# Delta net's triangular inverse: first levels in 32x32 blocks instead of 64x64

**Profile.** How to read it: one execution, slowest core, us unless ns; L and a number is a source line. 1 busy time by engine, 2 the same in 40 slices (tenths; PEclk the granted TensorE clock), 3 DMA queues, 4 the chain that set the end, 5 groups by cost and what they waited for, 6 DMA issues and landing times.

```text
span 1932.6 us, 25141 instructions
## 1 busy us (share of the span) xinstructions
PE 1866.4 (97%) x10216; PEld 1114.5 (58%) x10216; DVE 911.5 (47%) x1596; ACT 582.1 (30%) x861; POOL 108.3 (6%) x120
## 2 busy tenths in 40 slices
PE   7999999999999999999999999999999999999998
PEld 4777875333333333333333333687888887878886
DVE  5764465233323332332332323586675455566544
ACT  3445441111111111111111111554434343555432
POOL 1530000000000000000000000030410000000000
PEclk9999999999999999999999999999999999999999
DMA  7352389999999999999999999542145454436452
GB/s 248 136 211 100 129 303 372 423 433 431 427 432 433 431 428 433 434 430 430 431 434 431 431 427 428 190 164 99 59 147 188 163 208 169 158 131 240 153 202 82
DMA packets 93475, 560.33 MB, mean 290 GB/s; under 512 B 3536, under 2 KB 9040, under 8 KB 79568
## 3 DMA queue, kind: packets, MB, share of 16 engines
q1 hardware_dynamic: 90432, 551.60, 70.5%
q10 hardware_dynamic: 2960, 7.53, 1.2%
HBM read 558.08 MB, written 1.05 MB: 289 GB/s over the span
## 4 chain that ended last, share of the span: by engine, by line
PE 66%; DMA 18%; DVE 7%; POOL 4%; ACT 3%; issue 2%; SPq 0%; ACTq 0%; POOLq 0%; DVEq 0%
PE ps L1321 14%; DMA ring<-in_w_gate_up_dram 10%; PE ps L971 10%; PE ps L972 10%; PE ps L973 10%; PE ps L1358 8%; DMA arena<-in_w_gate_up_dram 8%; PE ps L1251 2%; PE ps L1263 2%; POOL small L908 2%; DVE arena L2900 1%; PE ps L1590 1%; PE ps L1340 1%; POOL small L905 1%; PE ps L1467 1%
## 5 line engine op out<-in xcount | busy, mean ns | idle before, releaser
L1321 PE MATMUL ps<-ring,arena 128*64 128x512 f32 x1216 | 277.0, 610 | 11.8 <-DMA ring<-in_w_gate_up_dram 11.8
L2754 DVE TENSOR_SCALAR arena<-ps 128x512 f32<-128x512 f32 x32 | 22.1, 692 | 515.9 <-PE ps L1321 515.9
L2303 DVE TENSOR_TENSOR split_w<-ring,split_w 128x1024 fp32r<-128x1024 f32 (+2 forms) x176 | 204.0, 1205 | 82.1 <-ACT split_w L2097 81.6
L971 PE MATMUL ps<-split_w,act_parts 128*128 128x512 f32 (+1 forms) x544 | 209.7, 386 | 2.0 <-issue 1.0
L973 PE MATMUL ps<-split_w,act_parts 128*128 128x512 f32 (+1 forms) x544 | 205.6, 378 | 0.0
L972 PE MATMUL ps<-split_w,act_parts 128*128 128x512 f32 (+1 forms) x544 | 205.2, 377 | 0.0
L2097 ACT ACTIVATE split_w<-ring 128x1024 fp32r<-128x1024 f32 (+2 forms) x176 | 171.7, 1033 | 109.7 <-PE ps L973 109.7
L1321 PE MATMUL ps<-arena 128*64 128x512 f32 x832 | 189.4, 608 | 10.3 <-DMA arena<-in_w_gate_up_dram 10.0
L1321 PEld LDWEIGHTS ps<-ring,arena 128*64 128x64 f32 x1216 | 86.7, 140 | 190.1 <-issue 169.8
L1979 ACT ACTIVATE arena<-arena 128x512 f32<-128x512 f32 x32 | 20.2, 630 | 456.6 <-DVE arena L2754 456.6
L1358 PE MATMUL ps<-ring,arena 128*64 128x512 f32 x640 | 141.7, 595 | 0.1
(11 more groups left out here) (384 smaller groups left out, 2756.2 us busy)
## 6 DMA issues: line engine op xcount, KB each, us to landing
ring<-in_w_gate_up_dram SPq DMA_DIRECT2D x34, 4096.0 KB, 37.0
arena<-in_w_gate_up_dram SPq DMA_DIRECT2D x22, 4096.0 KB, 37.0
ring<-in_w_down_rows_dram SPq DMA_DIRECT2D x17, 4096.0 KB, 39.0
ring<-in_f_w_dram SPq DMA_DIRECT2D x28, 2048.0 KB, 8.2
arena<-in_w_down_rows_dram SPq DMA_DIRECT2D x11, 4096.0 KB, 38.9
ring<-in_w_in_dram SPq DMA_DIRECT2D x14, 2048.0 KB, 8.5
arena<-in_w_gate_up_dram SPq DMA_DIRECT2D x8, 2048.0 KB, 15.7
ring<-in_w_gate_up_dram SPq DMA_DIRECT2D x8, 2048.0 KB, 16.7
```

Of the source, the lines that this page charges most:

```text
L971: pe.matmul(dst, lh, rh, start=start, stop=False)
L1321: mm = pe.matmul(ps[half, bank, :], xeT[:, 2 * c + j, :], w[:, j, col:col + 512], start=False, stop=(c == 3 and j == 1), skip_group_check= ...
L2303: dve.tensor_tensor(part_place(load, 1, k, n)[:, s_, :], raw_place(load, k, n)[:, s_, :], part_place(load, 0, k, n)[:, s_, :], ALU.subtract)\
L2754: dve.tensor_scalar(gate_c, ps[:, 1, :], 7.0, None, ALU.min).then_inc(m_clipped, 1)
```

**Starting point.**

| | before |
|---|---|
| time, median of 3 executions | 1933.04 us (1931.62 to 1933.71) |
| span of the profiled execution | 1932.6 us |
| TensorE busy | 1866.4 us (97%), 10216 matmuls |
| VectorE busy | 911.5 us (47%) |
| ScalarE busy | 582.1 us (30%) |
| GpSimd busy | 108.3 us (6%) |

**Reference program.**

```python
def chunk_gated_delta_rule(q, k, v, g, beta):
    bsz, nh, seq, dk = q.shape
    dv = v.shape[-1]
    c = GDN_CHUNK
    n = seq // c
    q = q.astype(F32).reshape(bsz, nh, n, c, dk)
    k = k.astype(F32).reshape(bsz, nh, n, c, dk)
    v = v.astype(F32).reshape(bsz, nh, n, c, dv)
    gc = jnp.cumsum(g.reshape(bsz, nh, n, c), -1)
    beta = beta.reshape(bsz, nh, n, c)
    tril = jnp.tril(jnp.ones((c, c), bool))
    tril_strict = jnp.tril(jnp.ones((c, c), bool), -1)
    diff = gc[..., :, None] - gc[..., None, :]
    decay = jnp.where(tril, jnp.exp(jnp.where(tril, diff, 0.0)), 0.0)
    k_beta = k * beta[..., None]
    v_beta = v * beta[..., None]
    low = jnp.where(tril_strict, jnp.einsum('bhncd,bhnsd->bhncs', k_beta, k) * decay, 0.0)
    rhs = jnp.concatenate([v_beta, k_beta * jnp.exp(gc)[..., None]], -1)
    sol = lax.linalg.triangular_solve(low, rhs, left_side=True, lower=True, unit_diagonal=True)
    u, w = sol[..., :dv], sol[..., dv:]
    attn_intra = jnp.where(tril, jnp.einsum('bhncd,bhnsd->bhncs', q, k) * decay, 0.0)
    q_dec = q * jnp.exp(gc)[..., None]
    k_dec = k * jnp.exp(gc[..., -1:] - gc)[..., None]
    chunk_decay = jnp.exp(gc[..., -1])

    ...
```

**Modification.** Levels 1 to 4 are now done in 32x32 blocks: a step has 16 matmuls of 32x32 for each product in place of 8 of 64x64, with four blocks along the diagonal of the array. The level from 32 to 64 becomes four steps with 32x32 products between the blocks, and the join of the 64-blocks stays, so the steps are 16 + 4 + 4 = 24 as before. X and its transpose lie side by side (`both_32`) and one VectorE operation of 128x256 updates both. GpSimd makes all 16 masked copies (`level_ct`) ahead, each 128x128, and then splits the low halves of the first output weight load, which VectorE did. ScalarE copies the 32x32 diagonal blocks out of `LT` (four copies for each group), casts the first load's parts at steps 3, 6, 9 and 12, and copies X into 64-wide form. The second load's casts and low halves move behind the loop, among the products with the inverse and the gating. The full inverse `XT` is filled by VectorE with a masked 128x512 operation, not by GpSimd. The last turn of X (`left_turn(3)`) moves into the loop, behind the third `left_product`, and the last multiplication of z with its gain moves from step 3 to behind the loop.

```diff
     levels = []
-    for l in range(6):
+    for l in range(5):
         b = 1 << l
-        i, j = t[None, 0:64], t[:, None] % 64
+        i, j = t[None, 0:32], t[:, None] % 32
         levels.append((i // (2 * b) == j // (2 * b)) & (i % (2 * b) >= b) & (j % (2 * b) < b))
-    levels += [t[None, 0:64] == t[:, None] % 64, np.zeros((P, 7 * 64))]
+    levels += [t[None, 0:32] == t[:, None] % 32, t[:, None] // 32 == np.arange(32)[None, :]]
     causal = np.where(t[:, None] >= t[None, :], 0.0, NEG)
     late = np.concatenate([1.0 * l for l in levels] + [np.zeros((P, P)), causal, tiled(back)], 1)
     f = lambda a: np.ascontiguousarray(a, np.float32)
...
     events += [("pair", 0), ("v_turn", 2), ("z", 0), ("v_turn", 3)]
     for group in range(1, 4):
         events += [("pair", group), ("left_turn", group - 1), ("z", group)]
-    return events + [("left_turn", 3)]
+    return events
 
 
 GDN_TIMELINE = gdn_timeline()
 
 FIRST_XT = [1, 3, 5, 7]
 FIRST_X = [2, 4, 6, 8]
-GDN_SPLITS = {5 + 8 * i + 2 * q: (LOAD_GDN_OUT + i, q) for i in range(2) for q in range(4)}
+GDN_CASTS = {3 + 3 * q: (LOAD_GDN_OUT, q) for q in range(4)}
+POOL_PARTS = 4
+STEPS_32, STEPS_64 = 16, 20
+STEPS = 24
 PRE_QUARTERS = 4 * (PRE_LOADS - FULL_LOADS)
 PRE_HIGHS = 12
...
         vb = area(6144, 4, 512)
         k_dec, k_beta = area(8192, 2, 512), area(9216, 2, 512)
         o_gdn = area(8192, NT, D)
-        X_64, XT_64 = area(10240, 4, 256), area(11264, 4, 256)
+        both_32, X_64 = area(10240, 4, 2, 128), area(11264, 4, 256)
+        X_32, XT_32 = both_32[:, :, 0], both_32[:, :, 1]
         XT, LT = area(12288, 4, 512), area(15872, 4, 512)
-        LT_64 = area(13312, 4, 256)
+        level_ct, LT_32 = area(17920, 4, 4, 128), area(19968, 4, 128)
         act_high, act_low = act_parts[:, 0], act_parts[:, 1]
         conv = area(10240, 2, S)
         unit_sq, unit = area(10752, 512), area(11264, 2, 512)
         decay = area(14336, 2, 512)
-        level_ct, left = area(2048, 2, 256), area(2560, 2, 256)
+        left = area(2560, 2, 256)
         U0, w1T = area(2048, 2, 512), area(3072, 2, 512)
         state, U1 = area(10240, 2, 512), area(11264, 2, 512)
...
                 c = unit_ss[:, 4 * (n % 2):4 * (n % 2) + 4]
                 power(c, 4, 1.0, EPS, un_scale)
             pool.wait_ge(late_in, 16)
-            by_64 = lambda ap: ap.rearrange("p (h n) -> p h n", n=64)
-            for n in range(20):
-                level, group = n // 4 + 1, n % 4
-                pool.wait_ge(gd_lt, group + 1)
-                if n < 2:
-                    pool.wait_ge(gd_lt, 4)
-                else:
-                    pool.wait_ge(iv_t1, n - 1)
-                pool.tensor_tensor(by_64(level_ct[:, n % 2]), by_64(LT_64[:, group]),
-                                   levels[:, level, None, :].broadcast_to([P, 4, 64]), ALU.mult)\
-                    .then_inc(iv_ct, 1)
-            pool.wait_ge(iv_ct, 20)
+            by_32 = lambda ap: ap.rearrange("p (h n) -> p h n", n=32)
+            pool.wait_ge(un_back, 8)
+            pool.wait_ge(gd_diff, 1)
+            pool.memset(X_64[0:64], 0.0).then_inc(iv_ct, 1)
             for group in range(4):
-                pool.wait_ge(iv_x, 8 + 16 + group + 1)
-                full = XT[:, group].rearrange("p (h n) -> p h n", n=P)
-                pool.tensor_copy(full[0:64, :, 0:64], by_64(XT_64[0:64, group]))
-                pool.tensor_copy(full[64:P, :, 64:P], by_64(XT_64[64:P, group]))
-                pool.memset(full[64:P, :, 0:64], 0.0).then_inc(iv_ct, 1)
+                pool.wait_ge(gd_e, 2 * group + 2)
+                for level in range(1, L_LEVELS):
+                    pool.tensor_tensor(by_32(level_ct[:, group, level - 1]), by_32(LT_32[:, group]),
+                                       levels[:, level, None, :].broadcast_to([P, 4, 32]), ALU.mult)\
+                        .then_inc(iv_ct, 1)
+            for q in range(POOL_PARTS):
+                load, s_ = LOAD_GDN_OUT, slice(2 * q, 2 * q + 2)
+                pool.wait_ge(pre_cast, PRE_QUARTERS + parts_done(load, q))
+                pool.tensor_tensor(part_place(load, 1, KD, 512)[:, s_, :],
+                                   raw_place(load, KD, 512)[:, s_, :],
+                                   part_place(load, 0, KD, 512)[:, s_, :], ALU.subtract)\
+                    .then_inc(pool_split, 1)
 
             def ln_scales(i):
                 pool.wait_ge(ln_square, i + 1)
...
             def split_wait(load, k, kn):
 
                 part_, inside = divmod(k, kn // parts_of(load))
-                if inside == 0:
-                    pe.wait_ge(split_ready, parts_done(load, part_))
+                if inside == 0 and load == LOAD_GDN_OUT:
+                    pe.wait_ge(pool_split, part_ + 1)
+                elif inside == 0:
+                    pe.wait_ge(split_ready, lows_done(load, part_))
 
             def turned_wait(first, tile, k):
 
...
                     mm = pe.transpose(ps[:, bank, j * P:(j + 1) * P], src(j), ident)
                 return mm
 
-            eighths = [(slice(64 * j, 64 * j + 64), slice(64 * h, 64 * h + 64))
-                       for j in range(4) for h in range(2)]
+            blocks_32 = [(slice(32 * j, 32 * j + 32), slice(32 * q, 32 * q + 32))
+                         for j in range(4) for q in range(4)]
+
+            def left_turn(group):
+
+                pe.wait_ge(iv_x, FIRST_XT[group])
+                if group == 0:
+                    pe.wait_ge(v_scaled, 4)
+                else:
+                    pe.wait_ge(iv_x, FIRST_X[group - 1])
+                for j, at in blocks_32:
+                    mm = pe.matmul(ps[at, 3, j], XT_32[at, group, j], ident[at, at], start=True,
+                                   stop=True)
+                mm.then_inc(iv_y, 1)
+
             for kind, n in GDN_TIMELINE:
                 if kind == "conv":
                     g, load = G_QKV + n, LOAD_QKV + n // 4
...
             for z in range(2, 4):
                 read_out(pe, G_Z + z)
 
             def left_product(n):
+
                 group, b = n % 4, 4 * (n % 2)
-                if n < 20:
-                    pe.wait_ge(iv_ct, n + 1)
+                if n < STEPS_32:
+                    pe.wait_ge(iv_ct, 1 + 4 * group + n // 4 + 1)
                 pe.wait_ge(iv_x, 8 + n - 3 if n > 3 else FIRST_X[n])
                 if n >= 2:
                     pe.wait_ge(iv_t1s, n - 1)
-                if n < 20:
-                    for j, at in eighths:
-                        mm = pe.matmul(ps[at, b, j], level_ct[at, n % 2, j], X_64[at, group, j],
-                                       start=True, stop=True)
+                if n < STEPS_32:
+                    for j, at in blocks_32:
+                        mm = pe.matmul(ps[at, b, j], level_ct[at, group, n // 4, j],
+                                       X_32[at, group, j], start=True, stop=True)
+                elif n < STEPS_64:
+                    for j in range(4):
+                        for h in range(2):
+                            above, below = slice(64 * h, 64 * h + 32), slice(64 * h + 32, 64 * h + 64)
+                            c = slice(32 * j, 32 * j + 32)
+                            mm = pe.matmul(ps[below, b, c],
+                                           LT[above, group, j * P + 64 * h + 32:j * P + 64 * h + 64],
+                                           X_32[above, group, c], start=True, stop=True)
                 else:
                     for j in range(4):
                         c = slice(64 * j, 64 * j + 64)
                 mm.then_inc(iv_t1, 1)
 
             def both_products(n):
+
                 group, b = n % 4, 4 * (n % 2)
                 pe.wait_ge(iv_t1s, n + 1)
                 if n >= 2:
                     pe.wait_ge(iv_x, 8 + n - 1)
-                if n < 20:
-                    for j, at in eighths:
-                        pe.matmul(ps[at, b + 1, j], XT_64[at, group, j], left[at, n % 2, j],
+                if n < STEPS_32:
+                    for j, at in blocks_32:
+                        pe.matmul(ps[at, b + 1, j], XT_32[at, group, j], left[at, n % 2, j],
                                   start=True, stop=True)
-                    for j, at in eighths:
-                        mm = pe.matmul(ps[at, b + 2, j], left[at, n % 2, j], XT_64[at, group, j],
+                    for j, at in blocks_32:
+                        mm = pe.matmul(ps[at, b + 2, j], left[at, n % 2, j], XT_32[at, group, j],
                                        start=True, stop=True)
+                elif n < STEPS_64:
+                    for j in range(4):
+                        c = slice(32 * j, 32 * j + 32)
+                        pe.matmul(ps[32:64, b + 1, c], XT_32[32:64, group, c], left[32:64, n % 2, c],
+                                  start=True, stop=True)
+                        for h in range(2):
+                            above, below = slice(64 * h, 64 * h + 32), slice(64 * h + 32, 64 * h + 64)
```

(176 more changed lines are left out.)

**Predicted.** TensorE was taken to bound the loop: 31.6 us become 21 us, a gain of 10.6 us, plus 0.7 us for the earlier start, less 2.3 us, sum -9 us. Predicted 1924 us, between 1917 and 1931.5 us 8 times in 10.

**After the run.** The kernel now needs 1.1% more time.

The changed kernel takes 1954.89 us (1952.46 to 1955.87, 4 executions) against 1932.33 us (1931.26 to 1933.71) for the kernel before, beside which it ran: ratio 1.011, 95% interval 1.0098 to 1.0122. The profiled execution has a span of 1950.6 us, 18.0 us more than that of before, so the traces show the greater part of the 22.6 us between the medians; it was the shortest of the four executions, 1952.46 us.

A forecast was written before the change was run, and what follows sets the result against it.

The forecast's parts named there:

- Where the change acts, TensorE bounds the loop: Loop over the levels before the change: TensorE hardly idles, 20 steps take 31.6 us, 1.58 us each.
- A product falls to 0.25 to 0.45 us: Each of a loop step's three products, from about 0.65 us, if the 32x32 matmuls overlap on four blocks.
- The limit is the round of TensorE, ScalarE's copy and VectorE's update: Loop in 32x32 blocks: this round plus four casts sets 1.0 us a step, 16 us for 16 steps.
- the new four steps and the joins: End of the loop: new four steps at 1.2 us take 5 us; the last four, before, took 3.9 us.
- The way to be slower: Loop: matmuls cost per instruction, 0.93 us a product, 50 us in place of 31.6 us; chance of slower 0.11.
- 2.3 us off for weight splits behind the loop and for a lower clock: Among the products with the inverse: moved splits and TensorE's lower clock after a gappier loop cost 2.3 us.
- The earlier start: Start of the loop over the levels: it begins sooner, a gain of 0.7 us.

**Why the prediction was wrong.**

The prediction was 1924 us, faster, with 0.11 for slower; measured were 1954.89 us.

The main cause: TensorE ran out of instructions. The 16 steps in 32x32 blocks have 16 x 3 x 16 = 768 matmuls of 32-bit floats, each two weight loads and two matmuls for the engine, 3072 instructions in place of 1920 in the 20 steps before. They arrive in packets of 16 KB, about 253 recorded instructions each, one every 3.7 us; 12 packets are 44 us, and the steps took from 1354.27 to 1399.43 us, 45.2 us. In it TensorE stood idle for 20.8 us in pauses of 1.5 to 1.95 us, waiting for no other engine and no data. With half the instructions for the same streamed columns the kernel took 1932.3 us, with a quarter 1923.85 us, and with 14 us of unused array work put into the pauses 1954.04 us, as without it. (The first two leave weights out, so their inverse is not the right one; they show what the time hangs on.)

1. "Where the change acts, TensorE bounds the loop": right for the kernel before, whose products stood back to back at 0.47 us. What wasn't read there is that 32 instructions in 0.47 us are 256 in 3.7 us, just the pace at which packets came in the kernel after. In the trace of before seven packets start between 1361.1 and 1384.7 us, one every 3.9 us on average. The loop had no room for more instructions. A slip that hardly changed the sum: the product at 1389.02 us is the third of the four joins of the 64-blocks, not the first, which starts at 1385.99 us between the last products of the steps before it.

2. "A product falls to 0.25 to 0.45 us": right while instructions last. 16 matmuls of 32x32 took 0.43 us at a granted clock of 0.50 (1.2 GHz), half of the 0.85 us of 8 matmuls with 64x64 weights and as many streamed columns each, 32, at that level. The Trainium skill, TensorE: Matmul & The Clock Gate, Part 3, says that matmuls on different tiles of the array run at the same time; the trace agrees, with twice the matmuls on four tiles in half the time of those on two.

3. "The limit is the round of TensorE, ScalarE's copy and VectorE's update, 1.0 us a step, 16 us for 16 steps": this is the step that failed. The steps took 2.8 us each, 45.2 us in all. The round itself was sized well: with a quarter of the instructions the steps took 1.01 us each. What failed was leaving the arrival of the instructions out of the sum, at nothing, where it was the limit. That the kernel with a quarter of the instructions took 1923.85 us, the predicted time to 0.2 us, is in part luck: its loop started 2.3 us earlier than before, not 0.7 us, and lost 0.1 us behind the joins, not 2.3 us, while the new four steps and the joins took 11.0 us (1371.30 to 1382.33 us), not 5 + 3.9 us.

4. The way to be slower, "a matmul costs its instruction rather than its columns, 0.93 us a product, about 1951 us", came true in its size: 45.2 us / 48 products = 0.94 us, and 1954.89 us. The time did go by the number of instructions, but by how fast they arrive and not by what one costs once it is there: between the pauses a product took 0.43 us, 13.4 ns for each matmul record. The 0.93 us was twice the 0.47 us of the kernel before, which probably belongs to the array, so that it met the pace of the packets was luck. It was given 0.11 with no row against it.

5. "2.3 us off for weight splits behind the loop and for a lower clock": the products with the inverse took 18.15 us against 17.28 us. With a quarter of the instructions, and the same splits moved there, they took 17.37 us at a granted clock of 0.89, so the splits cost about 0.1 us, and the rest goes with the clock, granted at 0.85 on average there and at 0.90 before. It was granted at 0.50 from 1360 to 1410 us. From the first product of the third join to the products with the inverse it took 4.9 us (1404.92 to 1409.80 us) at 0.50 against 3.9 us at 1.00 before. Together that is 1.9 us, so this term was sized well. The earlier start, put at 0.7 us, was 3.2 us.

6. The masks made ahead did what they were to do: the three waits of 1.01 us for GpSimd's copies in the loop of before do not occur after. They were worth 3 us at most, where 20.8 us of pauses came in.

The Trainium skill, Runtime: NRT & Kernel Launch, Instruction fetch mechanics, says that instructions come in 16 KiB blocks of 256; the trace agrees, with 0.16 MB in ten packets. It also says that crossing a block is mostly hidden; here no pause showed where a block lasted 3.7 us, in the loop of before, and each cost 1.5 to 1.9 us where a block was used up in 2 us, so there the measurement decides. What sets the 3.7 us stays open; in 1361 to 1398 us nothing but those packets was moved, at 2% of the DMA engines, so it is not traffic of this kernel.

**What to carry to other kernels.**

Count the instructions of a stretch as well as its work: here TensorE got no more than one block of about 256 in 3.7 us, 29 ns for a weight load and a matmul, and a matmul of 32-bit floats is two such pairs. Smaller tiles that need more matmuls pay only where the loop stays under that pace; otherwise the number has to come down. The runs here brought it down by streaming more columns for each weight, with weights left out; a correct kernel with fewer instructions was not tried. In a trace the sign is "issue" pauses at equal counts of instructions that cut groups anywhere, with a packet of the instruction queue for each.

**What was not expected of the hardware.**

- TensorE's instructions arrived in packets of about 256 and on average no faster than one each 3.7 us, whatever they held: ten packets in 37 us with the array busy for 19.47 us and for 30.84 us at a granted clock of 0.50, and with half the count, at 1.00, five packets that start between 1365.0 and 1379.9 us, also 3.7 us apart.
- The granted clock stayed at 0.50 from 1362 to 1410 us although the records show TensorE busy for 48.00 of 48.00 us, with 32x32 matmuls and one of 128x128 by 512 columns ahead of each 16.
- A product of 8 matmuls with 64x64 weights took 0.47 us with 32 streamed columns as with 64 at clock 1.00, and 0.85 us with 32 at 0.50.
- Pauses fell in the middle of a product: not a dependency but the count, 126 and 127 matmul records between the first ones shown, set their place.
